# Two layers of attention and routed experts on one core: router logits taken from the residual, choices by comparison, the join of the experts summed by TensorE

## The edit

Router: TensorE turns x itself (not h), and multiplies it by w2 = w_router * (1 + m[4]) * g_ffn, made per layer in columns; the norm's factor is multiplied in afterwards, and m[3] @ w_router, summed by a matmul with ones, goes into the bias. The turns and logits of tiles 0 and 1 stand inside the second slab of `wo`. h is still made, for the experts. Choices come from comparing all pairs within a group. The rank matmuls accumulate in PSUM with a triangle that includes the diagonal, so that ranks count from 1. Modulation slabs (1, 2) and (1, 3) both stand behind the logits.

Start: x first, the constants in four parts, slabs 0 and 2, the first half of the first projection slab, slabs 1 and 3, its second half.

Experts: gate, up and down are laid out on the host as [128 rows of 4096], so that every part of 1 MB is 128 runs of 8 KB (before: gate and up 8 KB, down 4 KB).

Join: x of tiles 1 and 2 is put into PSUM by a matmul with the identity ahead of the last expert; the last two experts' results are gated before they are joined; the gated rows are added by identity matmuls; the norms read the sum from PSUM. SP holds the second slab of layer 1's projection until the gathers have landed.

The diff, cut to its core:

```diff
@@ SP
-            for n, (kind, l, j, _s) in enumerate(jobs):
+            sp.dma_start(x[:, 0, :], ...)           ; sp.dma_start(x[:, 1:3, :], ...)
+            for lo, hi in ((C_ID, C_UP), (C_G, C_QK)): ... .then_inc(S("ld_par"), 16)
+            for kind, l, j, _s in jobs:             # mod 0, mod 2, qkv 0 (half), mod 1, mod 3, qkv 1, qkv 2, ...
                 load(kind, l, j)
...
             def part(l, i, m, half, before, e=None):
...
+                sp.dma_start(to, src.rearrange("a p n -> (a p) n")[:, 2048 * half:2048 * (half + 1)]).then_inc(sem, 16)
...
+                sp.wait_ge(*at("sq_ffn", l, NT))
+                sp.wait_ge(*at("h_ready", l, 1))
                 for m, half in PARTS:
                     part(l, 2, m, half, at("logits", l, NT))
...
             for kind, l, j in jobs_b:
+                if (kind, j) == ("qkv", 1):
+                    sp.wait_ge(*at("ld_y2", 0, 32))
@@ POOL
+                        pool.dma_start(gate_join[CAP * g:CAP * (g + 1), vec, :], ...)      # four of 128 KB
@@ PE
+            def first_projection():                 # first half of k for each tile, then the second half
...
+                        elif t == 1:
+                            mod_slot(0, 1)
+                            mod_slot(0, 3)
+            def carry(t):
+                for g in range(2):
+                    pe.matmul(PS[:, JOIN[t] + g, :], ident, x[:, t, 512 * g:512 * (g + 1)], start=True, stop=False)
+            def add_rows(l, t):
+                pe.wait_ge(*at("r_ready", l, t))
+                for g in range(2):
+                    mm = pe.matmul(PS[:, JOIN[t] + g, :], ident, yk[0][:, t, 512 * g:512 * (g + 1)], start=False, ...)
...
+            def beside_wo(l):
+                def f(j, t, k):
+                    if (j, t, k) == (1, 0, 4):
+                        sum_shifts(l)               # waits for VectorE's ffn_cols
+                    if j == 1 and t and k == 2:
+                        x_turn(l, t - 1, (0, 1))
+                    if j == 1 and t and k == 6:
+                        logits(l, t - 1)
+                    if (j, t, k) == (1, 2, 7):
+                        x_turn(l, 2, (0,))
...
+                turn_ffn(l)
+                project(l, "wo", 2, oT, oT_ready(l), within=beside_wo(l))
+                logits(l, 2, (0,))
+                x_turn(l, 2, (1,))
+                logits(l, 2, (1,))
                 if l == 0:
+                    pe.wait_ge(*at("hr_dve", 0, 2))
                     for slot in MOD_BY_RANKS:       # (1, 2) and (1, 3)
                         mod_slot(*slot)
                 ranks(l)
@@ DVE, attn_to_ffn: ahead of the second slab
+                        ffn_cols(l)                 # 2 sums, 2 products of 16 and 8 columns, 4 products of 128
+                        router_bias(l)              # a reduce of 256 columns, a sum of 32
@@ DVE, route
+                for t in range(NT):
+                    ins = dve.scalar_tensor_tensor(sg_[:, E * t:E * (t + 1)], PS[:, 6, ...], rs[:, t:t + 1], cbc[...], ALU.mult, ALU.add)
+                ins.then_inc(S("lg_ready"), 1)
+                scaled_x(l, 2)
...
+                link(dve.tensor_tensor(ties, s_j, s_i, ALU.is_equal))           # 192 columns
+                dve.tensor_reduce(gs, p6, X, ALU.max)
+                link(dve.tensor_tensor(beats, s_j, s_i, ALU.is_gt))
+                dve.tensor_reduce(gm, t3(gs, 3), X, ALU.max)
+                link(dve.tensor_tensor(ties, ties, before, ALU.mult))
...
+                link(dve.tensor_tensor(beats, beats, ties, ALU.add))
...
+                link(dve.tensor_reduce(place4, beats, X, ALU.add))
...
-                for k, o in enumerate((oh1, oh2)):  # two rounds of arg-max, eleven linked operations
+                dve.scalar_tensor_tensor(t3(oh, 12), place4, 1.5, inside, ALU.is_lt, ALU.mult).then_inc(S("oh_ready"), 1)
+                shifted_x(l, 2)
                 dve.wait_ge(*at("ranks", l, 1))
-                dve.tensor_copy(rk, PS[:, 2, 0:48]) ...                         # eight operations
+                done(dve.tensor_tensor(rkm..., PS[:, 2, 0:48], oh, ALU.mult), *at("ranks_ready", l, 1))
                 hot_pair(l, 0, rkm)
@@ DVE, end of layer 1
-            add_rows(1, 0); add_rows(1, 1); add_joined(1, 0); add_joined(1, 1)
-            last_norm(0); add_rows(1, 2); last_norm(1); add_joined(1, 2); last_norm(2)
+            weighted(1, 0)                          # 3 operations of 1024 columns
+            weighted(1, 1)                          # 2
+            keep_gated(1, 1)                        # 2 of 512
+            weighted(1, 2)                          # 2
+            add_first(1)                            # 1
+            last_norm(1); last_norm(0); last_norm(2)
@@ ACT, experts
-                keep_y(0) ... scale_y(l, 0) ... keep_y(1)
+                act.activation(ss[0:1, 24:25], cf[0:1, C_ONE:C_ONE + 1], ACT.Sqrt)        # the root's table, early
```

More of the change, by code:

```diff
@@ L259, in add @@
                 n += 1
-            for j in range(4):
-                add("mod", 0, j)
-            for j in range(3):
+            for j in (0, 2):
+                add("mod", 0, j, j)
+            add("qkv", 0, 0, 4)
+            for j in (1, 3):
+                add("mod", 0, j, j)
+            n = 5
+            for j in (1, 2):
                 add("qkv", 0, j)
@@ new lines, in sum_shifts, with x_turn @@
+            def sum_shifts(l):
+                pe.wait_ge(S("cols_ready"), 3 * l + 3)
+                pe.matmul(PS[:, 7, 0:256], ones, shifted.rearrange("p v k e -> p (v k e)"),
+                          start=True, stop=True).then_inc(S("cols_turned"), 1)
+            def x_turn(l, t, sides):
+                B = (1, 3) if t % 2 == 0 else (5, 7)
+                for half in sides:
+                    pe.wait_ge(*at("x_attn", l, NT * half + t + 1))
+                    if t == 1 and half:
+                        pe.wait_ge(S("cols_ready"), 3 * l + 4)
+                    if t == 2:
+                        pe.wait_ge(*at("hr_dve" if half else "hr_act", l, 1))
@@ L698, in logits @@
-                mm.then_inc(S("logits"), 1)
+            def logits(l, t, sides=(0, 1)):
+                if t == 0:
+                    pe.wait_ge(S("cols_ready"), 3 * l + 3)
+                for half in sides:
+                    pe.wait_ge(*at("hr_dve" if half else "hr_act", l, t + 1))
+                    for k in range(4 * half, 4 * half + 4):
+                        mm = pe.matmul(PS[:, 6, E * t:E * (t + 1)], hTr[:, t % 2, half, P * (k % 4):P * (k % 4 + 1)],
+                                       w2[:, min(t, 1), k, :], start=(k == 0), stop=(k == KC - 1))
+                    if half:
+                        mm.then_inc(S("logits"), 1)
@@ L704, in ranks @@
-                pe.matmul(PS[:, 2, 64:112], ones, R(0, 48), start=True, stop=True).then_inc(S("ranks"), 1)
+                pe.matmul(PS[:, 2, 0:48], upper, R(0, 48), start=True, stop=False)
+                pe.matmul(PS[:, 2, 16:48], ones, R(0, 32), start=False, stop=False)
+                pe.matmul(PS[:, 2, 32:48], ones, R(0, 16), start=False, stop=True).then_inc(S("ranks"), 1)
+                for t in range(NT):
+                    mm = pe.matmul(PS[:, 3, 0:16], ones, R(16 * t, 16), start=(t == 0), stop=(t == NT - 1))
@@ L706, in experts @@
+                mm.then_inc(S("ranks"), 1)
             def experts(l):
                 base = moe_base[l]
-                second = [l * len(range(s // 3, E, DEEP)) for s in range(3 * DEEP)]
+                second = [l * len(range(s // 3, E, DEEP)) + (s == place[("qkv", 0, 0)][0]) for s in range(3 * DEEP)]
                 def tag(b):
@@ L1751, in _ @@
                 square("attn", junk[t], t)
-            for j in range(4):
+            for j in (0, 2, 1, 3):
                 take_mod(0, j)
```

482 lines of the change are left out of this document (286 added, 196 removed).

## What the kernel has to compute

```python
for l in range(2):
    m = silu(cond) @ w_mod[l] + b_mod[l]                  # six vectors of 1024, for prompt and sample
    h = rms_norm(x, g_attn[l]) * (1 + m[1]) + m[0]
    x = x + m[2] * (attention(h @ w_qkv) @ w_o)           # grouped heads in layer 0, differential in layer 1
    h = rms_norm(x, g_ffn[l]) * (1 + m[4]) + m[3]
    s = sigmoid(h @ w_router + b_router)                  # 16 experts in 4 groups of 4
    # a group's score is the sum of its two best; the best group is kept, and its two best experts
    # take the token, with their s over the sum of both as weights
    x = x + m[5] * (weighted sum of down(silu(gate(h)) * up(h)) over the two experts)
y = rms_norm(x, g_final)
```

## Where the time went without the edit

| | us |
|---|---|
| three runs | 1090.77, 1091.88, 1092.35 |
| median | 1091.88 |
| the profiled execution's own time | 1088.49 |
| its span | 1086.7 |
| busy in it: PE, DVE, ACT, POOL | 936.5, 370.5, 211.1, 51.6 |

### One profiled run, no edit

How to read it: one execution, slowest core, us unless ns; L and a number is a source line. 1 busy time by engine, 2 the same in 40 slices (tenths; PEclk the granted TensorE clock), 3 DMA queues, 4 the chain that set the end, 5 groups by cost and what they waited for, 6 DMA issues and landing times.

```text
span 1086.7 us, 14108 instructions
## 1 busy us (share of the span) xinstructions
PE 936.5 (86%) x5420; PEld 454.0 (42%) x5420; DVE 370.5 (34%) x906; ACT 211.1 (19%) x555; POOL 51.6 (5%) x75
## 2 busy tenths in 40 slices
PE   3899999977899898996699999989768998989860
PEld 3445777444333332332344446654433333323320
DVE  1208544355421111113502205873554211111135
ACT  2222643021000000001310005770210000000011
POOL 0000011000000000011000000010000000000110
PEclk8999999997999999999799999999869999999995
DMA  9944688449799999999543325486367999999961
GB/s 377 425 183 177 255 331 330 154 163 391 285 417 418 416 418 419 415 419 421 212 175 104 128 78 195 189 362 207 133 256 294 418 418 418 416 418 417 418 248 58
DMA packets 57252, 325.33 MB, mean 299 GB/s; under 512 B 6412, under 2 KB 6668, under 8 KB 36044
## 3 DMA queue, kind: packets, MB, share of 16 engines
q1 hardware_dynamic: 42016, 281.27, 64.1%
q0 software_dynamic: 10032, 34.51, 8.3%
q10 hardware_dynamic: 5120, 8.39, 2.0%
HBM read 306.26 MB, written 17.99 MB: 298 GB/s over the span
## 4 chain that ended last, share of the span: by engine, by line
PE 61%; DMA 21%; DVE 10%; SPq 3%; ACT 2%; issue 2%; POOL 0%; DVEq 0%; ACTq 0%; POOLq 0%
PE PS L570 24%; PE PS L788 13%; PE PS L835 7%; DMA work<-in_w_up_dram 5%; DMA ring<-in_w_up_dram 5%; DMA ring<-in_w_down_dram 3%; PE PS L541 3%; PE PS L650 3%; DMA ring<-in_w_qkv_a_dram 3%; DMA ring<-y_scratch,rti 2%; PE PS L617 2%; SPq L322 2%; PE PS L632 2%; DMA modsb<-h_scratch,idxi 2%; PE PS L721 1%
## 5 line engine op out<-in xcount | busy, mean ns | idle before, releaser
L570 PE MATMUL PS<-ring,work 128*128 128x512 f32 x624 | 271.8, 596 | 5.7 <-DMA ring<-in_w_qkv_a_dram 2.3
L570 PEld LDWEIGHTS PS<-ring,work 128*128 128x128 f32 x624 | 118.6, 191 | 153.0 <-issue 146.5
L788 PE MATMUL PS<-ring,gate_bc 128*64 128x512 f32 x704 | 159.7, 606 | 8.9 <-DMA ring<-in_w_up_dram 4.5
L1349 DVE TENSOR_TENSOR gate_bc<-gate_bc,PS 128x256 f32<-128x256 f32 x36 | 15.2, 422 | 289.2 <-ACT gate_bc L1691 289.0
L788 PEld LDWEIGHTS PS<-ring,gate_bc 128*64 128x64 f32 x704 | 51.9, 139 | 102.4 <-issue 97.2
L835 PE MATMUL PS<-ring,work 128*64 128x512 f32 x384 | 87.6, 596 | 7.6 <-DMA ring<-in_w_down_dram 4.3
L1691 ACT ACTIVATE gate_bc<-PS 128x256 f32<-128x256 f32 x36 | 13.8, 383 | 299.8 <-PE PS L788 299.8
L788 PE MATMUL PS<-work,gate_bc 128*64 128x512 f32 x320 | 70.8, 594 | 0.0
L541 PE MATMUL PS<-ring,cs 128*32 128x128 f32 x1536 | 51.6, 292 | 21.4 <-DMA ring<-in_w_mod_dram 19.3
L541 PEld LDWEIGHTS PS<-ring,cs 128*32 128x32 f32 x1536 | 44.3, 117 | 26.4 <-DMA ring<-in_w_mod_dram 19.8
L835 PEld LDWEIGHTS PS<-ring,work 128*64 128x64 f32 x384 | 27.1, 137 | 56.9 <-issue 50.1
(11 more groups left out here) (244 smaller groups left out, 837.9 us busy)
## 6 DMA issues: line engine op xcount, KB each, us to landing
ring<-in_w_mod_dram SPq DMA_DIRECT2D x24, 2048.0 KB, 11.4
ring<-in_w_gate_dram SPq DMA_DIRECT2D x44, 1024.0 KB, 22.2
ring<-in_w_up_dram SPq DMA_DIRECT2D x44, 1024.0 KB, 23.4
ring<-in_w_down_dram SPq DMA_DIRECT2D x44, 1024.0 KB, 20.1
work<-in_w_gate_dram SPq DMA_DIRECT2D x20, 1024.0 KB, 21.4
work<-in_w_up_dram SPq DMA_DIRECT2D x20, 1024.0 KB, 22.4
work<-in_w_down_dram SPq DMA_DIRECT2D x20, 1024.0 KB, 23.7
ring<-in_w_qkv_b_dram SPq DMA_DIRECT2D x6, 2048.0 KB, 17.9
```

The source lines that it names most:

```text
L570: mm = pe.matmul(PS[:, 2 * t, :], lhs[:, k, P * t:P * (t + 1)], ring[:, s, 512 * k:512 * (k + 1)], start=(k == 0), stop=(k == KC - 1))
L788: mm = pe.matmul(PS[64 * g:64 * g + 64, 4 * b + 1, :], xTx[:, k, :] if b else xTp[:, k, CAP * (e % 2):CAP * (e % 2 + 1)], w[:, 0:2, 512 * ...
```

## Forecast, written ahead of the run

It took full expert-weight transfers and layer 1's projection on TensorE as fixed, with gains where engines wait in turn. Terms -5.0 - 5.3 - 6.2 - 0.4 - 9.0 - 10.0 = -35.9 gave a median of 1056.0 us, range 1045 to 1070.

## Measured

New time over old: 0.974, so faster.

| us | kernel before | changed kernel |
|---|---|---|
| runs | 1087.86 to 1092.35 | 1059.58, 1060.86, 1064.35, 1064.55 |
| median | 1091.33 | 1062.61 |
| ratio, 95% interval | | 0.974 (0.970 to 0.978) |
| profiled execution, its span | 1088.49, 1086.7 | 1064.35, 1062.6 |

The account below looks back on a forecast made before the run.

Parts of the forecast that it names:

- Its own signs of being wrong: Parts landing over 2.6 us apart, layer 1's projection starting over 13 us after the last down, or slow logits and slabs throughout.
- The rival "slower": Expert streams: relaid weights go slower, beyond 2.75 us per part the change is slower than before; chance 0.03.
- Join: Layer 0's last down to layer 1's projection: gatings, adds and norm start it at 518.3, not 529.00; -9.0 us.
- Layer 0's routing: From `wo` to the experts in layer 0: earlier logits and no dry spell, -5.3; with its stream's -0.2, -5.5.
- a rival (chance 0.11): Both layers: the routing change does not reach their ends if SP's issuing sets the streams; 1067.5 us, chance 0.11.
- End: Layer 1's last expert to the last norm: VectorE's chain ends 11.1 us sooner, taken as -10.0 (bounds -7.0 and -11.0).
- Layer 1's routing: From `wo` to the first one-hot in layer 1: earlier logits and shorter choices, -6.2 us (bounds -4.0 and -7.5).
- Streams: Expert weights: 8 KB down runs gain 1.4 us, less 1.3 for new `gate_join` loads; -0.2 per layer.
- Start: Layer 0's first projection: reordered loads let the first matmul start at 25.3, not 36.21; -5.0 us.
- The clock rival: Start, both routings, join and end: TensorE's slow clock gives back half the gain; 1066.5 us, chance 0.18.

Follow-up runs that it names:

- the old layout: The changed kernel with the down weights laid out in DRAM as before, in runs of 4 KB and not 8: 1065.70 us, ratio 0.977.
- the second profile: The changed kernel timed and profiled again with no edit: 1060.61 us, ratio 0.972.

## Review

### Why the prediction was right, and where it was off

**The sign and the size** came out, since six separate places were read and each gave something. The sum was 8 to 11 us too good against the two profiles and 7.2 against the medians, and several of its terms were mis-sized. Part of the agreement is luck: whether the start gives 6.1 or 2.9 is the clock's chance.

**Its own signs of being wrong.** Two of the three were seen. "A projection of layer 1 that starts over 13 us after the last down" came true, 13.9 and 13.7, and it points at the join, below. "Parts landing more than 2.6 us apart" came true as well, but it was set wrongly: from expert 3's down to the last down 73 parts land 2.88 us apart in layer 0, and before the change it was 2.93 (213.9 us). The rival "slower" took 2.5 us per part, as if nothing else shared the transfers, so its limit of 2.75 was passed before the change; with the old layout the distance is 2.98 and the kernel is still faster.

**Join, -9.0 for -5.9.** The term's chain started with gatings right behind the last down, and a projection 9.9 us after it; it was 13.9. The pieces: the gatings wait 1.5 us because VectorE is in the middle of tile 0's weighted sum, which starts late for two reasons at once: ScalarE is free of the last expert and its table load at 497.00, and tile 0's second gather lands at 497.14 (495.93 and 496.07 in the second profile). An earlier ScalarE alone would gain 0.14 us; the prediction had only the last gather in view. The add of tile 0 starts 1.8 later than reckoned in all; turns and rows at half clock 2.5; norm 0.3 quicker. "The four carry matmuls fit ahead of the last expert's weights" was wrong: TensorE had caught up with the landings, and they stood in the way (carries behind the join: 1.5 to 2.8 from the last landing on). The gathers were as said, 19.3 us, under 22, and shown by taking the hold away.

**Layer 0's routing, -5.5 for -2.0 and -6.2.** SP's order was named, but as a thing of 14 parts; what TensorE would wait for in between was not. It waited 6.38 us for expert 1's up; with that ahead of expert 2, layer 0 took 3 us less, like for like. That the stream absorbs the gain was a rival (chance 0.11): with the old layout it holds for all of layer 0's (+0.9) and half of layer 1's (-3.7, then +1.9), part of both being the 0.5 MB more that the change loads per layer. With the new layout -2.0 to -6.2 is the routing's and the layout's together.

**End, -10.0 for -7.7.** Of the 3.4 that lack from the unclipped 11.1, slow TensorE (3.20 for the add) took 1.5, the kind of loss that the low bound had at 3.4. The other 1.9 is that VectorE's chain started 0.7 us before the last landing, not 2.6: the landing had come forward and ScalarE, which starts the chain, had not come with it.

**Layer 1's routing, -6.2 for -4.5.** `wo` took 6.5 us more, not 5.2: mostly the slow matmuls behind the wait (6.62 for 5.3). The wait's own terms, 2.2 + 2.36 + 1.6 less 3.4, give 2.8 and not the 2.4 written; it was 2.04. The rest, 9.9 for 10.2 and 1.1 for 1.5, came close.

**Streams, -0.4.** The layout was taken at a third of 4 us a layer. It measured 7.1 and 2.7 in its stretches and 5.1 at the end, where the term had 2.8 for both layers. Without it the changed kernel took 1065.7.

**Start, -5.0 for -6.1 and -2.9.** A slow start was priced at 1.6; it costs 3.0. The first matmul's terms, 19.9 + 1.95 + 2.9, give 24.8 and not the 25.3 written; it was 24.6.

**The clock rival** (0.18, 1066.5) was in good part what happened: slow turns, rows and `wo` matmuls behind waits of TensorE of 2.0 to 3.8 us, and a slab at half clock in layer 1's attention (+1.9), for which no run here shows the reason. The time fell between this rival and the forecast. That idle is the cause in the join is shown where it was filled, with matmuls that nobody reads and with the carries (1.04 and 1.88 both times, for 1.94 and 3.62). A wait does not always cost this: behind the same wait of 2.2 us at the start the clock stayed up in five of eleven profiles. The rule of the Trainium skill ("TensorE: Matmul & The Clock Gate", what's actually happening) that activity releases the clock agrees. The rival of slower weights fell: 8 KB runs are faster.

The step that failed behind the join and the end, besides the terms' own sizes, is the sum itself: it adds terms for join and end that are measured from the last landing of before to a term that moves this landing. The faster stream uncovered work that had been hidden in front of it: with the old layout the same two terms measure 8.4 and 11.6.

### What to carry to other kernels

When a stream and the stage behind it both get faster, work out the stage again from the new landing: what other engines did under the wait comes into view. In a stage that TensorE fills, only its idle time counts and not when its main loop starts; small matmuls belong into the waits in front of that loop, where they can also hold the clock. In the order of loads, ask for each part who waits for it next, not only how many stand ahead.

### What was not expected of the hardware

- 4 KB against 8 KB runs for a third of the bytes: 217.6 against 210.3 and 211.7 us in one stream, 217.4 against 214.4 in the other.
- The first part of the first projection slab took 7.10 or 10.12 us in the same kernel from one execution to the next, behind the same wait of 2.2 us.
- Unlinked VectorE operations started 0.09 to 0.11 us after the start of a predecessor of 0.17 to 0.20 us (778.50, 778.61, 778.70, 778.79).
